# A hybrid attention and MLP layer on eight cores: far keys laid out by position modulo 4, and two halo queries worked over 512 columns

**Profile.** One profiled execution on the slowest core, in us unless ns is written; L12 is line 12 of the kernel. 1 busy time (PEld: TensorE's weight loads), 2 busy tenths in 40 slices (PEclk: granted clock), 3 DMA queues, 4 the chain that ended last, 5 costly groups with the idle time before them and its releaser, 6 DMA issues.

```text
span 291.3 us, 4920 instructions; the slowest of 8 cores (287.8 to 291.3 us)
## 1 busy us (share of the span) xinstructions
PE 280.3 (96%) x1914; PEld 252.0 (87%) x1914; DVE 188.8 (65%) x429; ACT 120.0 (41%) x227; POOL 1.7 (1%) x12
## 2 busy tenths in 40 slices
PE   4899999999999999999999999999999999999992
PEld 4688888888888889789999999999999999999981
DVE  0584663458655648588965046998777777777772
ACT  2854551441433514436665254433423232323253
POOL 2000000000000000000000000000000000000000
PEclk9599999999999999999999999999999999999999
DMA  6986985001833645999309679999999998424001
GB/s 133 315 244 190 280 303 145 2 0 52 240 103 113 163 128 153 322 318 316 120 14 277 212 191 310 344 315 356 327 350 342 336 323 280 146 77 138 8 0 72
DMA packets 17046, 58.67 MB, mean 201 GB/s; under 512 B 1904, under 2 KB 2160, under 8 KB 17024
## 3 DMA queue, kind: packets, MB, share of 16 engines
q1 hardware_dynamic: 17024, 58.37, 64.8%
HBM read 57.84 MB, written 0.52 MB: 200 GB/s over the span
## 4 chain that ended last, share of the span: by engine, by line
PE 94%; DMA 2%; DVE 1%; ACT 1%; SPq 0%; issue 0%; ACTq 0%; DVEq 0%
PE bank L901 29%; PE bank L846 12%; PE bank L848 12%; PE bank L847 12%; PE score L901 12%; PE bank L998 3%; PE bank L985 2%; DMA x_raw<-in_xt 2%; PE score L968 1%; PE score L969 1%; PE score L965 1%; PE score L847 1%; PE score L846 1%; PE score L848 1%; PE score L863 1%; PE bank L1040 1%
## 5 line engine op out<-in xcount | busy, mean ns | idle before, releaser
L901 PEld LDWEIGHTS bank<-h_own,a_ring 128*128 128x128 f32 x256 | 30.8, 190 | 1.2
L901 PE MATMUL bank<-h_own,a_ring 128*128 128x132 f32 x256 | 30.9, 276 | 0.0
L901 PEld LDWEIGHTS bank<-h_norm,b_early 128*128 128x128 f32 x256 | 30.1, 191 | 0.6
L901 PE MATMUL bank<-h_norm,b_early 128*128 128x130 f32 x256 | 30.6, 275 | 0.0
L497 ACT ACTIVATE act_z<-z_g 128x128 f32<-128x128 f32 x22 | 6.8, 309 | 49.8 <-DVE z_g L665 49.8
L623 DVE TENSOR_TENSOR wd_lo<-wd_raw,wd_hi 128x1024 fp32r<-128x1024 f32 x22 | 26.8, 1219 | 0.1
L846 PE MATMUL bank<-h_hi,wk_hi 128*128 128x512 f32 x64 | 25.3, 395 | 0.0
L847 PE MATMUL bank<-h_lo,wk_hi 128*128 128x512 f32 x64 | 25.0, 390 | 0.0
L848 PE MATMUL bank<-h_hi,wk_lo 128*128 128x512 f32 x64 | 25.0, 390 | 0.0
L464 ACT ACTIVATE wd_hi<-wd_raw 128x1024 fp32r<-128x1024 f32 x22 | 23.0, 1044 | 0.0
L901 PE MATMUL score<-h_norm,b_early 128*128 128x130 f32 x192 | 22.9, 275 | 0.0
(11 more groups left out here) (165 smaller groups left out, 508.4 us busy)
## 6 DMA issues: line engine op xcount, KB each, us to landing
b_early<-in_wb SPq DMA_DIRECT2D x40, 512.0 KB, 9.6
wd_raw<-in_wd SPq DMA_DIRECT2D x22, 512.0 KB, 9.0
a_ring<-in_wa SPq DMA_DIRECT2D x16, 512.0 KB, 7.2
b_late<-in_wb SPq DMA_DIRECT2D x12, 512.0 KB, 10.7
x_raw<-in_xt SPq DMA_DIRECT2D x7, 512.0 KB, 5.1
wv_raw<-in_wv SPq DMA_DIRECT2D x8, 256.0 KB, 4.8
wk_raw<-in_wk SPq DMA_DIRECT2D x4, 512.0 KB, 5.9
x_own<-in_xo SPq DMA_DIRECT2D x1, 528.0 KB, 8.1
```

Source lines behind the costliest of these rows:

```text
L901: ins = pe.matmul(p, tile[:, k, :], rhs(k), start=first and k == ks[0], stop=last and k == ks[-1])
```

**Starting point.**

- runs of the kernel, three: 292.94, 312.57 and 313.04 us
- their median: 312.57 us
- span of the profiled execution, slowest core (2): 291.3 us
- the profiled execution's own time: its span and what lies around it: 292.9 us if it is the lowest run, 1.6 us more than the span
- spans of the eight cores: 287.8 to 291.3 us
- TensorE matmul busy: 280.3 us, 96% of the span
- VectorE busy: 188.8 us, 65%
- ScalarE busy: 120.0 us, 41%
- moved by DMA: 58.67 MB

**Computes.**

```python
h = rmsnorm(x, norm1_g)
q, k, v, gate_b, gate_c, u = split(h @ w_in)      # 6 x 512 columns
attn = dilated_attention(heads(q) / 8, heads(k), heads(v))          # 8 heads of 64
attn = group_rmsnorm(attn, attn_out_g, 8)
y = group_rmsnorm(gate_b * causal_dwconv(gate_c * u, mix_conv_w), conv_out_g, 8)
x = x + concat([attn, y]) @ w_out
h = rmsnorm(x, norm2_g)
up = causal_dwconv(h @ ffn_up, ffn_conv_w)        # width 3, 2 x 2816 columns
x = x + (silu(gate) * val) @ ffn_down
return rmsnorm(x, final_norm_g)
```

**Change tried.** The host lays the first 768 keys out sorted by position modulo 4 (`key_order`): residue 0 in columns 0 to 191, then residues 1, 2 and 3, each in order of position. The last 256 keep their places. The tables are built from the same order. The halo queries stand at columns 894 and 895, whose residues are 2 and 3, so the keys that their mask lets through lie in columns 384 to 895: the residues 2 and 3, and the 128 columns ahead of the core's own rows. These are key tiles 3 to 6.

On the chip the halo's table and probabilities shrink from 1024 to 512 columns. The halo's scores take eight matmuls into one bank, its passes on VectorE and ScalarE are 512 wide, and it has one `tp` step with four transposes instead of two steps with eight. `pv` takes tile 3 first, then 0, 1, 2 and 7 with 128 columns (the own queries), then 4, 5 and 6 with 130.

```diff
+def turns(unit):
+    return (0,) if unit == "halo" else (0, 1)
+
+def key_order(S):
+    far = S - 2 * P
+    return [4 * m + g for g in range(4) for m in range(far // 4)] + list(range(far, S))
...
-            steps += [("tp", units[n - 2], 0), ("tp", units[n - 2], 1)]
+            steps += [("tp", units[n - 2], hf) for hf in turns(units[n - 2])]
...
+    HALO_KEY = S - P - HALF
+    HALO_TILES = range(HALO_KEY // P, HALO_KEY // P + HALF // P)
...
-            halo_prob = sb("halo_prob", [HALO_ROWS, S], F32, mixer)
+            halo_prob = sb("halo_prob", [HALO_ROWS, HALF], F32, mixer)
...
-                        act.activation(probT[:, :, tiles, 0:HALO],
+                        act.activation(probT[:, :, HALO_TILES[0]:HALO_TILES[-1] + 1, 0:HALO],
...
-                        high = link(dve.tensor_tensor(rows, score[0:HALO_ROWS, :], added, ALU.add))
+                        high = link(dve.tensor_tensor(rows, half(score[0:HALO_ROWS, :], 0), added, ALU.add))
                         dve.wait_ge(dve_chain, high)
-                        scores = score[HALO_LOW:HALO_LOW + HALO_ROWS, :]
+                        scores = half(score[HALO_LOW:HALO_LOW + HALO_ROWS, :], 0)
...
-                    for hf in range(2):
-                        if unit == "halo":
-                            for h in range(HEADS):
-                                ins = pe.matmul(half(score[0:HALO_LOW + HALO_ROWS, :], hf), q_halo[:, h, :],
-                                                half(k_parts[:, h, :], hf), start=h == 0, stop=h == HEADS - 1)
+                    if unit == "halo":
+                        for h in range(HEADS):
+                            ins = pe.matmul(half(score[0:HALO_LOW + HALO_ROWS, :], 0), q_halo[:, h, :],
+                                            k_parts[:, h, HALO_KEY:HALO_KEY + HALF], start=h == 0, stop=h == HEADS - 1)
...
-                    for c in range(NT // 2):
+                    for c in range(len(HALO_TILES) if unit == "halo" else NT // 2):
...
-                    for c in range(NT):
+                    others = [c for c in range(NT) if c not in HALO_TILES]
+                    order = [HALO_TILES[0], *others, *HALO_TILES[1:]]
+                    for c in order:
+                        seen = slice(HALO if c in others else 0, OWN)
                         for h in (2 * j, 2 * j + 1):
-                            ins = pe.matmul(pv_bank[own(h), 0:OWN], V[:, c, h * HD:(h + 1) * HD], probT[:, h, c, :],
-                                            start=c == 0, stop=c == NT - 1)
+                            ins = pe.matmul(pv_bank[own(h), seen], V[:, c, h * HD:(h + 1) * HD], probT[:, h, c, seen],
+                                            start=c == order[0], stop=c == order[-1])
...
-    key = P * (core + 1) - S + np.arange(S)[None, :]
+    key = P * (core + 1) - S + np.array(key_order(S))[None, :]
...
-        turned = np.ascontiguousarray(rows.T).reshape(KT, P, S)
+        turned = np.ascontiguousarray(rows.T[:, key_order(S)]).reshape(KT, P, S)
```

More of the change, by code:

```diff
@@ L536, in _ @@
                     if unit == "halo":
-                        act.activation(probT[:, :, tiles, 0:HALO],
-                                       t[:, 0:NT // 2 * HALO_ROWS].rearrange("p (c h t) -> p h c t", c=NT // 2, h=HEADS),
+                        act.activation(probT[:, :, HALO_TILES[0]:HALO_TILES[-1] + 1, 0:HALO],
+                                       t[:, 0:len(HALO_TILES) * HALO_ROWS].rearrange("p (c h t) -> p h c t", c=len(HALO_TILES), h=HEADS),
                                        ACT.Copy).then_inc(turn_drained, 1)
@@ L960, in _ @@
                     pe.wait_ge(k_split, 2 * (heads[-1] // 2 + 1))
-                    for hf in range(2):
-                        if unit == "halo":
-                            for h in range(HEADS):
-                                ins = pe.matmul(half(score[0:HALO_LOW + HALO_ROWS, :], hf), q_halo[:, h, :],
-                                                half(k_parts[:, h, :], hf), start=h == 0, stop=h == HEADS - 1)
-                        else:
+                    if unit == "halo":
+                        for h in range(HEADS):
+                            ins = pe.matmul(half(score[0:HALO_LOW + HALO_ROWS, :], 0), q_halo[:, h, :],
+                                            k_parts[:, h, HALO_KEY:HALO_KEY + HALF], start=h == 0, stop=h == HEADS - 1)
+                    else:
+                        for hf in range(2):
                             pe.matmul(half(score, hf), q_hi[:, unit, HALO:OWN], half(k_parts[:, unit, :], hf), start=True, stop=False)
@@ L989, in _ @@
                     j = s[1]
-                    pe.wait_ge(turn_drained, max(tp_number["tp", unit, 1] for unit in ("halo", 2 * j, 2 * j + 1)) + 1)
+                    pe.wait_ge(turn_drained, max(tp_number["tp", unit, turns(unit)[-1]] for unit in ("halo", 2 * j, 2 * j + 1)) + 1)
                     if j == 0:
@@ L1063, in position_tables @@
         halo[h] = np.where(halo_logs > MASKED, -2.0 ** -(h + 1) * halo_dist + halo_logs, MASKED)
-    return first.astype(np.float32), (0.5 * logs).astype(np.float32), halo.reshape(heads * HALO, S).astype(np.float32)
+    at = slice(S - P - S // 2, S - P)
+    assert np.delete(halo_logs, np.arange(S)[at], 1).max() == MASKED
+    return first.astype(np.float32), (0.5 * logs).astype(np.float32), halo[:, :, at].reshape(heads * HALO, -1).astype(np.float32)
 def kernel(x, norm1_g, w_in, mix_conv_w, attn_out_g, conv_out_g, w_out, norm2_g, ffn_up, ffn_conv_w, ffn_down,
```

**Forecast.** The prediction took the order of work on TensorE to bound the kernel. Its terms, 1.86 + 0.17 + 0.30 + 0.04 = 2.37 us, came off 292.94 to give 290.6 us, with a range of 289.2 to 311.5.

**Outcome.** Change in run time: -0.92%.

| | before | changed |
|---|---|---|
| median of the fast runs | 293.12 us (3 runs) | 290.6 us (4 runs, 289.95 to 291.05) |
| ratio | | 0.9908, 95% interval 0.9887 to 0.9929 |
| span of the profiled execution | 291.3 us | 289.2 us |
| first halo score matmul to pv 0, chain | 13.34 us | 10.75 us |

By the bound of 2% this is no change; by its own interval it is a small gain, 2.7 us (0.0092 of the 293.2 us that the kernel before's three runs take on average). One run of the changed kernel (328.47 us, with cores 4 to 7 at a granted clock of 0.84 to 0.93) and two of the kernel before (312.57 and 313.04 us) took over 6% longer than the others of the same kernel and are left out; with all five runs of each the medians are 290.78 and 293.55.

What follows compares the result with a forecast made beforehand.

Steps and rivals of the forecast that it cites:

- What bounds it: Whole kernel: the order of work on TensorE, busy for 96% of the span; removing an instruction moves all that follows.
- Term 1, the scores: Halo scores on TensorE: taking out eight of 16 matmuls at 0.2325 us each saves 1.86 us.
- Term 2, the wait: Scores of head 2 behind the halo's softmax: TensorE's wait for VectorE goes, saving 0.17 us (bounds 0 and 0.4).
- The cover: Behind the halo's scores: VectorE is ready 0.9 us before TensorE reaches the scores of head 2.
- What is late next: Scores of head 3: VectorE has head 2's maximum ready 0.7 us before TensorE arrives, so no new wait.
- Term 3, the transposes: Halo transposes on TensorE: four of eight go, saving 0.30 us (bounds 0.15 and 0.40).
- Term 4, the values: The pv matmuls: four of eight tiles lose 2 of 130 columns; worked out at 0.06 us, taken as 0.04.
- Is the gain kept?: To the end: yes; one `a_ring` tile's lead falls from 13.2 to 11.1 us, and MLP transfers follow TensorE.
- weight load only: Rival at the halo's scores: the eight matmuls save 0.98 us instead of 1.86, giving 291.5 us; 4%.
- the passes do shrink: Denies a rival: halo passes do not shrink with their columns, VectorE's leg stays on the path, 290.9 us; 4%.
- pairing is kept: Denies a rival in pv: narrow matmuls stop two heads running side by side, 3.3 us more, 293.9 us; 4%.
- the transfers don't hold the end: Denies a rival in the MLP: a late weight tile makes TensorE wait on line 901, 292.9 us; 8%.

Runs made afterwards that it cites:

- both runs: Kernel before with eight halo score matmuls instead of 16: 11.47 to 11.49 us from first halo score to pv 0; changed kernel with eight put back: 12.60 or 12.61.
- the 384 column version: Changed kernel with far keys sorted by whether the halo's mask reaches them, halo cut to 384 columns: ratio 0.9914 to the kernel before, median 290.47 us.

**Why the prediction was right, and where it was not.**

- **What bounds it**: TensorE's order of work. Held: what was taken from its stream around the halo came off D on all eight cores, and pv 0 to the end did not change by more than the scatter of the cores.
- **Term 1, the scores**: 1.86 forecast, 1.86 by both runs, 0.2325 a matmul. By the 131 ns of the Trainium skill (TensorE: Matmul & The Clock Gate, Back-to-back issue gap) it would have been 1.05; the measurement differs and decides.
- **Term 2, the wait**: the direction held and the size failed. I took 0.17 with an upper bound of 0.4; it was 0.48. This is the step that failed: I had read the matmul's wait row as the whole cost of the wait. The missing 0.26 shows as the first score matmul's 0.50 instead of 0.24: with nothing to wait for, TensorE starts it 0.24 us before the transposes ahead of it are through, and a late releaser takes that overlap away as well. The weight load's row in the trace before had the fuller number, an idle of 0.41. The last 0.05 was at head 3, which I had called level: before, its first weight load started at 130.70, just behind line 790's end at 130.64, and its matmul 0.01 us ahead of the end of the transposes; in the changed kernel it starts 0.07 ahead of it.
- **The cover**: 0.63 us and not the 0.9 of term 2. The same 0.24 is the error: I timed TensorE's arrival by the end of the transposes. VectorE's leg itself came out as worked out, some 1.75 us.
- **What is late next**: nothing, as forecast. At head 3 the changed trace has VectorE done at 128.36 us and the first weight load at 128.99, so the cover there is about 0.6, for 0.7 forecast.
- **Term 3, the transposes**: 0.30 forecast, 0.25 measured. Four of eight saved less than half of 0.60, so part of it doesn't go with the count: 8, 4 and 3 transposes take 0.60, 0.35 and 0.28. It lay within the bounds of 0.15 and 0.40.
- **Term 4, the values**: 0.04 forecast, 0.06 to 0.07 measured. The working of the prediction had given 0.06, and it took 0.04 without a reason.
- **Is the gain kept?** Yes. The transfers never showed among TensorE's waits; the lead of the one `a_ring` tile shrank to 10.9 us, for 11.1 worked out, because the gain ahead of it was larger.
- **The sum**: 2.37 forecast; the terms came to 1.86 + 0.48 + 0.25 + 0.06 = 2.65, and the ratio to 2.7 (2.1 to 3.3). The time was 290.6 us in the table above and 290.8 over all five runs, for 290.6 forecast. That it fits to 0.2 us is in part luck. The gain was 0.3 larger than I had it, and the run of 292.94 that I started from was the lowest of the kernel before, whose table value is 0.2 higher; the two errors nearly cancel. The range of 289.2 to 311.5 was so wide, to take in the two heights of the runs before, that lying in it says little of the mechanism; D says it.
- **The rivals**: weight load only is out (D is 11.48, not 12.36); the passes do shrink (to 682 and 679 ns from 1.22 us); pairing is kept (1.91 us a pv); the transfers don't hold the end (no wait for one).

**What to carry to other kernels.**

Where one engine is the path, price a removed instruction by its start-to-start distance in the chain, and price a removed wait by the whole change that it makes in the chain, including the overlap that the first instruction behind it loses; the wait row alone was short by more than half here. On TensorE the idle of the weight load came within 0.03 us of the cost in the two cases measured. For effects under 1% of the time, compare the distance between two fixed instructions of the stream on all cores, at a granted clock of 1.00: it repeated to 0.01 or 0.02 us where the spans of one execution differ by 3. The last half microsecond (the 384 column version) showed in that way, and not in six timed runs each.

**What the runs showed of the hardware.**

- A float32r score matmul of the halo with 384 columns takes 1.39 / 8 = 0.174 us and one with 512 takes 1.85 / 8 = 0.231, at a granted clock of 1.00: 0.45 ns a column, and almost no fixed part.
- Alternating the two heads in pv is worth 1.37 us each time (3.28 against 1.91) with the same median row length of 273 ns, so the lengths of rows say nothing of it.
- A score matmul released late loses more than its wait row lists: 0.17 listed for 0.43 lost, 0.5 for 0.79, and none for 0.08.
- VectorE's pass of line 788 in the kernel before costs as much over 16 partitions as over 128: 1.22 us at 1024 columns in both. For 16 partitions it takes 0.68 us at 512 columns and 0.55 at 384. So in these passes the columns count and not the partitions.
